# Normalising, transposing and projecting tile by tile behind two MLP blocks

**Profiler page.** One profiled execution on the slowest core, in us unless ns is written; L12 is line 12 of the kernel. 1 busy time (PEld: TensorE's weight loads), 2 busy tenths in 40 slices (PEclk: granted clock), 3 DMA queues, 4 the chain that ended last, 5 costly groups with the idle time before them and its releaser, 6 DMA issues.

```text
span 1652.8 us, 21124 instructions
## 1 busy us (share of the span) xinstructions
PE 1603.4 (97%) x7633; PEld 1330.0 (80%) x7633; DVE 1002.5 (61%) x1142; ACT 661.6 (40%) x1065; POOL 468.6 (28%) x269
## 2 busy tenths in 40 slices
PE   8999999999999999999899999999999899999997
PEld 7688888877677788888788898988888778888885
DVE  4454555443457787877555656457344787777764
ACT  5342434343244344443343334463323544434341
POOL 1332000000004777774000000011002157777732
PEclk9999989999999999999999999999999999999998
DMA  5222213421112232324322222233323322414132
GB/s 211 77 90 66 75 52 102 153 90 51 52 64 103 102 114 89 116 87 144 93 89 79 75 77 80 87 130 126 104 89 102 137 90 83 146 66 143 63 113 102
DMA packets 43512, 161.61 MB, mean 98 GB/s; under 512 B 5096, under 2 KB 5440, under 8 KB 42800
## 3 DMA queue, kind: packets, MB, share of 16 engines
q1 hardware_dynamic: 40176, 144.89, 26.4%
q0 software_dynamic: 3264, 15.74, 2.7%
HBM read 156.32 MB, written 4.28 MB: 97 GB/s over the span
## 4 chain that ended last, share of the span: by engine, by line
PE 86%; DVE 7%; ACT 3%; issue 2%; POOL 2%; DMA 1%; POOLq 0%; DVEq 0%; SPq 0%; ACTq 0%
PE banks L1034 25%; PE banks L1036 25%; PE banks L1035 25%; DVE w_lo L1587 2%; PE banks L1249 1%; PE banks L1227 1%; PE banks L1309 1%; PE banks L1239 1%; PE banks L1141 1%; POOL w_down L1952 1%; PE banks L1260 1%; PE banks L1278 1%; PE banks L1175 1%; DVE sq L1627 1%; ACT w_hi L1347 1%
## 5 line engine op out<-in xcount | busy, mean ns | idle before, releaser
L1587 DVE TENSOR_TENSOR w_lo<-w_raw,w_hi 128x1024 fp32r<-128x1024 f32 x216 | 286.9, 1333 | 205.3 <-ACT w_hi L1347 203.8
L1034 PE MATMUL banks<-act_hi,w_hi 128*128 128x512 f32 x1024 | 402.2, 393 | 3.7 <-DVE act_lo L1699 3.5
L1036 PE MATMUL banks<-act_hi,w_lo 128*128 128x512 f32 x1024 | 398.7, 389 | 0.0
L1035 PE MATMUL banks<-act_lo,w_hi 128*128 128x512 f32 x1024 | 398.6, 389 | 0.0
L1347 ACT ACTIVATE w_hi<-w_raw 128x1024 fp32r<-128x1024 f32 x216 | 227.4, 1060 | 257.5 <-DMA w_raw<-in_weights 180.3
L1034 PEld LDWEIGHTS banks<-act_hi,w_hi 128*128 128x128 f32 x1024 | 192.3, 188 | 45.1 <-issue 2.9
L1036 PEld LDWEIGHTS banks<-act_hi,w_lo 128*128 128x128 f32 x1024 | 192.2, 188 | 40.4
L1035 PEld LDWEIGHTS banks<-act_lo,w_hi 128*128 128x128 f32 x1024 | 192.4, 188 | 38.9
L1034 PE MATMUL banks<-w_hi,a_hi 128*128 128x512 f32 x400 | 156.4, 391 | 3.5 <-DVE sums_x L1661 1.3
L1035 PE MATMUL banks<-w_lo,a_hi 128*128 128x512 f32 x400 | 155.7, 389 | 0.0
L1036 PE MATMUL banks<-w_hi,a_lo 128*128 128x512 f32 x400 | 155.7, 389 | 0.0
(11 more groups left out here) (338 smaller groups left out, 2457.2 us busy)
## 6 DMA issues: line engine op xcount, KB each, us to landing
w_raw<-in_weights SPq DMA_DIRECT2D x216, 512.0 KB, 3.6
w_down<-in_weights SPq DMA_DIRECT2D x48, 512.0 KB, 6.3
wide<-share_dram POOLq DMA_DIRECT2D x3, 1024.0 KB, 7.0
x_tok<-in_x SPq DMA_DIRECT2D x4, 512.0 KB, 5.2
w_first<-in_weights SPq DMA_DIRECT2D x4, 512.0 KB, 8.4
x_tok<-in_x POOLq DMA_DIRECT2D x1, 2048.0 KB, 10.2
x_dram<-x_tok POOLq DMA_DIRECT2D x1, 2048.0 KB, 6.5
x_tok<-x_dram POOLq DMA_DIRECT2D x1, 2048.0 KB, 8.7
```

The lines of the kernel that those rows point to most:

```text
L1034: pe.matmul(out_ap, lhs[0], rhs[0], start=start, stop=False)
L1035: pe.matmul(out_ap, lhs[0], rhs[1], start=False, stop=False)
L1036: return pe.matmul(out_ap, lhs[1], rhs[0], start=False, stop=stop)
L1587: dve.tensor_tensor(w_lo[:, slot, :], landed(kind, raw), w_hi[:, slot, :], ALU.subtract).then_inc(lo_w, 1)
```

**Starting point.**

| what | value |
|---|---|
| time, median of 3 (range) | 1651.74 us (1648.48 to 1655.14) |
| the profiled execution's own time | 1654.63 us |
| its span | 1652.8 us |
| TensorE (PE) busy | 1603.4 us, 97% |
| VectorE (DVE) busy | 1002.5 us, 61% |
| ScalarE (ACT) busy | 661.6 us, 40% |
| GpSimd (POOL) busy | 468.6 us, 28% |
| mean DMA rate | 98 GB/s |
| granted TensorE clock, mean | 0.988 |
| wait of PE for a_own ahead of the flip (L1121) | 2.6 us |

**Computes.**

```python
# first block, its end
    h = rms_norm(x, norm_mlp[l])
    x = x + jnp.square(jax.nn.relu(h @ w_up[l])) @ w_down[l]
return rms_norm(x, norm_final)
...
# second block
n = rms_norm_2(h, norm_mix_pre[l])
proj = jnp.einsum('bsd,de->bse', n, w_in[l])     # z_gmlp, q, k, v, gates
...
q = partial_rope(q.reshape(B, S, n_heads, HEAD_DIM))
k = partial_rope(k.reshape(B, S, n_heads, HEAD_DIM))
# three patterns of windowed attention, mixed; a gated MLP branch; merged
...
mix_out = jnp.einsum('bsd,de->bse', merged, w_out[l])
h = h + rms_norm_2(mix_out, norm_mix_post[l])

n2 = rms_norm_2(h, norm_mlp_pre[l])
hid = jnp.square(jax.nn.relu(jnp.einsum('bsd,df->bsf', n2, w_up[l])))
mlp_out = jnp.einsum('bsf,fd->bsd', hid, w_down[l])
h = h + rms_norm_2(mlp_out, norm_mlp_post[l])
```

**Change tried.** Behind the first MLP, the two norms in a row (norm_final, then norm_mix_pre_2) become one chain: the sum of squares of x and that of x times the gain are taken side by side, and both scales come out of a few ScalarE operations on single columns; one VectorE pass writes the twice normalised tile h_tok, while GpSimd writes the residual x. Each tile is transposed by its own "turn2" step into two of banks 4 to 7. The last product of an MLP goes through its steps tile by tile, both column halves of a tile in a row. The value projection of the first attention pattern moves ahead of its query and key projections and waits for each token tile by itself. Behind the mix, the norms also go tile by tile, and the first up projection of the second MLP is computed in two halves of 256 tokens. At the end of the kernel the sum of squares, the scaling with the residual's add, and the store go by halves of 512 columns. In every up projection, the last weight split and the last bank's split come later; the "flip" step of the first block moves two product steps later.

```diff
-        out += [("w_in_2", 0, D, 1024 + (PATTERNS * n + p) * width, 512) for n in range(3)]
+        out += [("w_in_2", 0, D, 1024 + (PATTERNS * n + p) * width, 512) for n in ((2, 0, 1) if p == 0 else range(3))]
...
-            half, b = divmod(i, banks)
+            half, b = divmod(i, banks) if not by_tile else (i % 2, i // 2)
+            bank = b if not by_tile else 2 * (b % 2) + half
...
-            if pairs:
-                at_step = {0: self.coming[0:4], 2: self.coming[4:7]}.get(i, [])
-                when = free if i == 0 else [("tile", self.count("tile_done", 0), j) for j in range(3)]
-                splits = [self.split_of(u, when if i == 0 else [when[j]]) for j, u in enumerate(at_step)]
+            if halved:
+                splits = [self.split_of(u, free) for u in (self.coming if i == 0 else [])]
+            elif pairs:
+                at_step = {0: self.coming[0:4], 2: self.coming[4:6], 3: self.coming[6:7]}.get(i, [])
+                when = [("tile", self.count("tile_done", 0), (2 if i == 3 else 0) + j) for j in range(2)]
+                splits = [self.split_of(u, free if i == 0 else [when[j]]) for j, u in enumerate(at_step)]
...
-    def rows_rms(name, src, tt):
-        s.add("rows_rms", ready=ready(), row=name, src=src, n=tt)
-
-    def rows_by(name, src, tt, row_n):
-
-        st = s.add("rows", counts={"rstd": 1, "xrows": 1}, row=name, src=src, n=tt, row_n=row_n)
+    def square(mode, tt, half, st, row_n):
+
+        made = s.count(("xg_first", "xg_last")[half], 1)
+        s.gained[mode, tt] = made[0]
+        s.add("square", mode=mode, n=tt, half=half, row_n=row_n, made=made, ready=[(st.bank, st.fill[0], 1)])
+
+    def moments(mode, tt):
+        st = s.add("moments", (), {"rstd": 2 if mode == "final" else 1}, mode=mode, n=tt)
+        s.rstd_at[mode, tt] = st.rstd[0]
+
+    def apply(mode, tt):
+
+        made = [s.gained[mode, tt], 0]
+        counts = {"final": {"xn": 1, "xrows": 1}, "mix": {"xrows": 1}, "last": {}}[mode]
+        st = s.add("apply", (), counts, mode=mode, n=tt, rstd=[s.rstd_at[mode, tt], 0], made=made)
         s.applied[tt] = st.xrows
+        s.scaled_at[tt] = st.xn
+
+    def again(tt):
+        st = s.add("again", (), {"rstd": 1}, n=tt, xrows=s.applied[tt])
+        s.rstd_at["again", tt] = st.rstd[0]
+
+    def gain(tt):
+        st = s.add("gain", (), {"xn": 1}, n=tt, rstd=[s.rstd_at["again", tt], 0])
+        s.scaled_at[tt] = st.xn
+
+    def turn2(mode, tt):
+        b = 4 + tt % 2 * 2
+        st = s.add("turn2", (b, b + 1), {"hi": 2}, mode=mode, n=tt, xn=s.scaled_at[tt])
+        return filled_by(st)
...
-    near_ready = filled_by(s.add("flip", SIDE))
     steps = chain(s.bank_steps("rg", "tok", "act"), s.bank_steps("qa", "T", "act"), s.bank_steps("ka", "T", "act"),
                   s.bank_steps("va", "tok", "act"))
+    go(steps, 2)
+    near_ready = filled_by(s.add("flip", SIDE))
     for n in range(last):
-        go(steps, 1 if n in (0, last - 1) else 2)
+        go(steps, 0 if n == 0 else 1 if n in (1, last - 1) else 2)
...
-    def block_end(tt):
-
-        if tt < TT:
-            rows_rms("norm_final", "x", tt)
-        if tt >= 1:
-            rows_by("norm_final", "x", tt - 1, 1)
-        if tt >= 2:
-            scale_by("x", tt - 2)
-        if tt >= 1:
-            scale_rms("x", tt - 1, "rows")
-        if tt == TT:
-            scale_by("x", TT - 1)
-
-    run_mlp("x", act_ready, block_end, lambda: s.add("load2", ready=all_out()))
-    block_end(TT)
-
-    act_ready = norm("norm_mix_pre_2", "act")
+    def first_end(steps):
+
+        turned_at = [None] * TT
+        for tt in range(TT):
+            square("final", tt, 0, next(steps), 1)
+            if tt >= 1:
+                apply("final", tt - 1)
+            if tt >= 2:
+                turned_at[tt - 2] = turn2("final", tt - 2)
+            square("final", tt, 1, next(steps), 1)
+            moments("final", tt)
+        next(steps, None)
+        steps = s.bank_steps("v2", "tok", "act", p=0, each=turned_at)
+        go(steps, 1)
+        apply("final", 3)
+        turned_at[2] = turn2("final", 2)
+        go(steps, 1)
+        turned_at[3] = turn2("final", 3)
+        go(steps, 16)
+        s.scaled_first = s.counts["xn"]
+        s.add("row2")
+
+    s.gemm("up", "T", "act", ready=act_ready, pairs=True)
+    run_mlp("x", lambda: s.add("load2", ready=all_out()), first_end)
...
-    go(project(0, act_ready), 16)
+    v_first = ready()
+    go(project(0), 16)
     for p in range(PATTERNS):
-        s.gemm("v2", "tok", "act", p=p)
-        v_ready, mine = ready(), roped[0]
+        if p > 0:
+            s.gemm("v2", "tok", "act", p=p)
+        v_ready, mine = v_first if p == 0 else ready(), roped[0]
...
-    s.gemm("copy", "tok", "act", ready=merged_ready, dst="y", blk=0)
-
-    def mixed(tt):
-
-        if tt < TT:
-            rows_rms("norm_mix_post_2", "y", tt)
-            rows_by("norm_mix_post_2", "y", tt, 4)
+    steps = s.bank_steps("copy", "tok", "act", ready=merged_ready, dst="y", blk=0)
+    for tt in range(TT):
+        square("mix", tt, 0, next(steps), 4)
+    next(steps, None)
+    steps, turned_at = s.bank_steps("copy", "tok", "act", dst="y", blk=1), []
+    for tt in range(TT):
+        square("mix", tt, 1, next(steps), 4)
         if tt >= 1:
-            scale_rms("x", tt - 1, "rows")
-            scale_by("x", tt - 1)
-
-    tile_by_tile(s.bank_steps("copy", "tok", "act", dst="y", blk=1), mixed)
-    mixed(TT)
-    act_ready = norm("norm_mlp_pre_2", "act")
-    s.add("clear", n=2, ready=all_out())
-    s.add("park", ready=all_out())
-
-    def end(tt):
-        if tt < TT:
-            rows_rms("norm_mlp_post_2", "y", tt)
+            apply("mix", tt - 1)
+        if tt >= 2:
+            gain(tt - 2)
+        moments("mix", tt)
         if tt >= 1:
-            rows_by("norm_mlp_post_2", "y", tt - 1, 5)
-
-    run_mlp("y", act_ready, end, lambda: None)
-    end(TT)
+            again(tt - 1)
+        if tt == 2:
+            turned_at.append(turn2("mix", 0))
+    next(steps, None)
+    turned_at.append(turn2("mix", 1))
+    of = []
+    s.add("half", of=of, ready=turned_at[0] + turned_at[1])
+    apply("mix", 3)
+    gain(2)
+    again(3)
+    turned_at.append(turn2("mix", 2))
+    gain(3)
+    turned_at.append(turn2("mix", 3))
+    s.add("clear", n=2, ready=all_out()[4:])
+    s.add("park", ready=all_out()[4:])
+    s.gemm("up", "T", "act", pairs=True, halved=turned_at[2] + turned_at[3], of=of)
+
+    def second_end(steps):
+        for tt in range(TT):
+            square("last", tt, 0, next(steps), 5)
+            if tt >= 1:
+                apply("last", tt - 1)
+            square("last", tt, 1, next(steps), 5)
+            moments("last", tt)
+        next(steps, None)
+        apply("last", 3)
+
+    run_mlp("y", lambda: None, second_end)
...
-                sp.wait_ge(x_rows, s.counts["xrows"] - TT + tt + 1)
-                sp.dma_start(out[P * tt:P * tt + P, :], x[:, tt, :]).then_inc(stored, 16)
-            sp.wait_ge(stored, 16 * TT)
+                for half in range(2):
+                    cols_of = slice(512 * half, 512 * half + 512)
+                    sp.wait_ge(out_made, 2 * tt + half + 1)
+                    sp.dma_start(out[P * tt:P * tt + P, cols_of], x[:, tt, cols_of]).then_inc(stored, 16)
+            sp.wait_ge(stored, 16 * 2 * TT)
...
+            def half_of(steps, side, ready, turn):
+
+                tokens = slice(2 * P * side, 2 * P * side + 2 * P)
+                wait_ready(pe, ready, turn)
+                for st in steps:
+                    if side == 0:
+                        begin(st.bank, st.fill[0], turn)
+                    for k in range(st.rows):
+                        if side == 0 and st.nth == 0 and k % 2 == 0:
+                            pe.wait_ge(lo_w, at(st.units[k // 2][0], turn, 1))
+                        mm = contract(st, k, k // 2, tokens)
+                        if side == 1 and st.nth == TT - 1 and k in (1, 3, 5):
+                            mm.then_inc(tile_done, 1)
+                    if side == 1:
+                        mm.then_inc(bank_done[st.bank], 1)
...
+                elif k == "half":
+                    half_of(st.of, 0, st.ready, turn)
+                elif k == "turn2":
+                    pe.wait_ge(xn_made, at(st.xn, turn, 1))
+                    src = h_tok if st.mode == "final" else y
+                    for g, b in enumerate(st.banks):
+                        begin(b, st.fill[g], turn)
+                        for c in range(4):
+                            mm = pe.transpose(psum[:, b, c * P:c * P + P], src[:, st.n, (4 * g + c) * P:(4 * g + c + 1) * P], ident[:])
+                        mm.then_inc(bank_done[b], 1)
...
+                elif k == "square":
+
+                    tt, part = st.n, slice(512 * st.half, 512 * st.half + 512)
+                    halves = [sumsq[:, 4 + tt:5 + tt], sumsq[:, 8 + tt:9 + tt]]
+                    if st.mode == "final":
```

(146 more changed lines are left out.)

79 lines of the change are left out of this document (37 added, 42 removed).

**Effect.** New time over old: 1.0156, so slower.

The changed kernel takes 1677.10 us (median; 1675.02 to 1681.68) against 1652.01 us of the kernel before in the same comparison (1648.48 to 1655.14). The ratio is 1.0156, with a 95% interval of 1.0127 to 1.0186. The rest of the 25.1 us between the medians is spread between executions: the profiled one of the changed kernel is the fastest of its four, that of the kernel before (1654.63 us) one of its slowest.

A forecast was written before the change was run, and what follows sets the result against it. The prediction took TensorE, busy 97% of the span, to bound the kernel. Its terms, -7.5 + 6 + 10 - 4.8 - 2.6 - 1, summed to about 0: no change, 1651 us, range 1641 to 1661.

The forecast's parts named there:

- the first MLP end: Behind the first MLP's last product: of a 12.8 us TensorE gap about 5 remain, so 7.5 us are removed.
- The mix end: Behind the mix projection: late VectorE gain passes stall TensorE, 21 us against a gap of 11.3, or 10 added.
- its terms, 5, 7, 7, 1.5 and 1: Mix end, us: tile 0 stall 5, before first up half 7, behind it 7, transposes 1.5, narrower products 1.
- the later weight split: In the up projections: the last weight split coming later gives back about 1 us.
- The rotation of the keys: First attention pattern: the value projection no longer hides the rotation, so attention waits about 6 us.
- The flip: First block's flip step: moving it gives back its 2.6 us wait.
- The end of the kernel: Behind the last eviction: half squares, one pass in halves and no GpSimd add take 4.8 us off.
- the first term: The -7.5 us in the forecast sum, for the gap at the first MLP end.

**Why the prediction was wrong: the chain of one tile had no price, nor had the clock behind a gap.**

The main cause of the measured 25 us is the new end of the mix projection, tile by tile and with the up projection in two halves. With that end alone put back, and all the rest of the change kept, the kernel took 1657.62 instead of 1677.10 us. The prediction had seen a loss there and set it too low; its largest error in one term is the first MLP end, where it forecast 7.5 us less and the stage got 2.0 us longer.

**The mix end: right mechanism, too small.** The prediction said that VectorE's late gain passes would stop TensorE three times and priced that end at 10 us over the kernel before (its terms, 5, 7, 7, 1.5 and 1, make 20.5, which is 9.2 over the old 11.3). It cost 16.5 in its own stretch and more behind it. The three gaps came out about as forecast: a wait of 4.7 us inside the projection, which with the transposes and slow products behind it made that projection 7.4 us longer, 8.0 us ahead of the first half and 6.56 between the halves. What was missing is mainly how the half products run. These are the windows of the changed kernel from the end of the mix projection on (us; busy time of PE, PEld, DVE, ACT and POOL; granted clock, DMA share, GB/s):

```profile
1307.27:1315.27 8.00, 2.13 (x9) 1.60 (x9) 5.70 (x7) 4.36 (x11) 0.59 (x1) 0.68 0.18 68
1315.27:1329.10 13.83, 13.83 (x96) 13.83 (x97) 2.12 (x2) 1.65 (x4) 0.00 (x0) 0.82 0.00 1
1329.10:1335.66 6.56, 2.13 (x18) 1.68 (x17) 3.77 (x5) 3.15 (x6) 0.00 (x0) 0.88 0.00 0
1335.66:1349.65 13.99, 13.99 (x97) 13.99 (x98) 8.33 (x6) 4.44 (x6) 4.05 (x2) 0.81 0.84 324
```

and the same stage of the kernel before, one gap and one up projection:

```profile
1295.19:1306.54 11.35, 5.87 (x34) 4.64 (x32) 7.00 (x9) 6.45 (x15) 0.59 (x1) 0.85 0.30 94
1306.54:1328.43 21.89, 21.89 (x96) 18.09 (x97) 16.14 (x14) 8.57 (x13) 7.01 (x4) 1.00 0.70 278
```

The two halves take 27.8 us, the whole took 21.9. The row's granted clock is a mean of its two levels, full and half: in the first half product the matmuls of 256 columns start 0.21 us apart at the half clock, up to 1320.3, and 0.12 apart at the full one. Eight times 1.44 us for 12 of them at full rate would be 11.5 a half, 23.0 for both; so by this estimate the narrower products cost about 1 us, as forecast, and the clock 4.8, which the forecast had left out. The Trainium skill's page "TensorE: Matmul & The Clock Gate" (section "Part 1: The HAM clock gate") states that the throttled clock is the default state and that activity releases it; the trace agrees, since both halves began at half rate behind a gap of 8.0 and of 6.6 us. Moving two steps, the transposes of the first tile behind the last tile's products and the gain of the last tile ahead of the transposes of the third, brought the kernel to 1667.94 us, 9.2 less with the same work: that much was a matter of queue places. The stop inside the projection went, and 9.8 and 3.9 us of gaps around the first half stayed. Beside the kernel with that end put back, this one still has 2.3 us more in gaps, 2.9 in the up projection and 3.8 in the down products behind it; no run takes these apart.

**Behind it, in the second MLP: not foreseen.** The prediction took 1 us off for the later weight split in the up projections; the rest of the second MLP got 4.0 us longer. Its first down products took 24.1 us, before the change 21.7, with a wait of 3.2 us for VectorE's sums (sums_y) in them; with the mix end put back they took 20.8, and 23.8 to 24.9 in the other four changed kernels, which all go through that end tile by tile, so this part came from the mix end too. In the loops of both MLPs every second down phase behind the first takes 19.8 to 20.3 us in all six kernels with the later split, where the kernel before takes 19.0; whether the split does that was not tried.

**The first MLP end: wrong sign.** The prediction held that of the old gap of 12.8 us only about 5 us, the transposes, would remain, since the tiles are normalised while TensorE works on others. It set no wait of TensorE for the norms and gave no reason why they would keep up. The stage got 2.0 us longer. The products of one tile take 5.4 us, and the work of ScalarE and VectorE on one tile did not run side by side: through the queues it formed one chain, ScalarE's single-column operations, its weight copy, VectorE's weight split, VectorE's eviction, GpSimd's product, ScalarE's squares. From one weight copy to the next ScalarE took 9.3 us (801.72 to 811.06) and then 11.9 (to 822.92), while it was busy for 4.9 and 6.0 us of that and VectorE for 4.7 and 5.6. The Trainium skill's "Perfetto Trace Analysis" (section "Tensor Engine Instruction (MATMUL, LD_WEIGHTS)") says that ScalarE, VectorE and GpSimd are strict FIFO; the trace agrees, as the eviction at 804.04 waited behind a split that it doesn't need. With only that pair swapped, so that VectorE evicts first, the kernel took 1670.80 us, 6.3 less, and the two loops 8.1 and 8.8 us; part of that can be GpSimd's product, which then took 1.29 us instead of 2.26. That is the step which failed: the norms of a tile were taken to keep pace with its products at no wait, and the chain that they form had no price. Even with the swap the stage lies 3.7 us under the kernel before, not 7.5.

**The rotation of the keys: right, a little small.** The prediction said that with the value projection moved ahead nothing hides VectorE's rotation of the keys, and that attention waits 6 us. The wait was 6.29 us, and the pause 8.2 us longer than before, since the scores behind the wait took 4.02 us, most of it at the half clock, where they took 2.42 at the full one. With the rotation left out the kernel took 1669.18 us, 7.9 less. With one product step put ahead of the scores it took 1674.99, 2.1 less, which is within the noise: the wait was down to 0.9 us, but later steps then waited 4.5 us for the softmax and its transposes.

**The flip: more than its wait.** The prediction took 2.6 us. Up to the first MLP the changed kernel gained 5.7, of which 2.0 lie next to the flip and 3.6 between the first attention's value products and the cross-attention's key products. There the granted clock is at its half level for 6.8 us of the changed kernel and for 17.1 us of the kernel before. The move of the flip is the only edit in that stretch, but it was not run alone. All six traced kernels with the new place of the flip have 6.8 us there and reach the first MLP at 477.6 to 479.1 us; of the kernel before there is one trace, at a mean granted clock of 0.988, where its other executions have up to 0.994. So how much of the 3.6 us is the flip's, and how much that one execution's, is open.

**The end of the kernel: right.** The prediction said 4.8 us less for half passes and no GpSimd add, and from the last product to the end it is 6.8 instead of 11.6 us.

Taken together: the forecast was -7.5 + 6 + 10 - 4.8 - 2.6 - 1, about 0; the stages measured +2.0, +8.2, +16.5, -4.8, -5.7 and +4.1 (both MLPs), which makes +20.3. The range missed because the first term had the wrong sign (9.5 us), the mix end cost 6.5 us more than its term, 4.8 of it the clock behind the gaps, and the second MLP lost where the forecast had a gain.

**What to carry to other kernels.**

Work that is split into tiles to hide behind a busy engine must be checked as a chain, not as loads: follow one tile through each in-order queue, write down what stands ahead of it that it doesn't need, and compare the time of that loop with the time of the products that cover it. A step that has to wait, such as a transpose of a tile that is not normalised yet or the split of a weight that is not copied yet, belongs behind whatever is already runnable in that queue; here two steps moved were worth 9.2 us and one pair swapped 6.3 us, with no work added or removed. Before moving a phase forward, look at what it had been covering, and price a new gap of TensorE with the slow matmuls that follow it.

**What the runs showed of the hardware that was not expected.**

The long gaps of this kernel cost more than their length. Behind the 6.3 us wait for the keys, eight score products took 4.02 us, where the same eight took 2.42 us behind a wait of 1.5 us; and the two half up projections, each behind a gap, ran their first 24 products in 5.2 us each, where 24 at full rate take 2.9.

GpSimd's gain product of 128x512 took 1.29 us when VectorE left it alone and 2.26 us at 804.81, beside two VectorE passes that also read two tiles from SBUF; one of these took 1.06 us instead of 0.69. The Trainium skill's "SBUF — State Buffer" (section "Who interferes with whom") says that a VectorE operation with both inputs in SBUF contends with GpSimd's reads; the trace agrees. With the eviction first, the same product took 1.29 us at its new place, while VectorE was idle.
